# A two-block transformer forward pass: projections that start before their norm factor is known, a rotation by shuffle, and weight splits that stand earlier

## What was changed

1. **Stage 1.** x arrives in the parts of `X_PARTS`, with units 0, 1 and 2 behind the first three. ACT and DVE split x·gain without the factor (`x_high`, `x_low`); jobs 0 to 5 (units 0 to 2 on both tiles) run on that, and their results are multiplied with the factor when a bank is emptied (`value`), then split (`high`, `low`). After job 2 (tile 0) and job 5 (tile 1) the same buffers are overwritten, chunk by chunk, with x·gain·factor (`scaled_value`, `scaled_high`, `scaled_low`), which jobs 6 to 11 read. ACT copies the factor to SBUF (`factor`). The norm's four TensorE steps stand between the products (`between`). POOL instead of DVE adds the second tile's squares, and subtracts no low parts. Five banks serve in place of four.
2. **Layer norm and Fourier mix.** The third tile's squares move from ACT to POOL; the splits of units `dft`+3 to `dft`+5 move up.
3. **Rotation.** `stream_shuffle` on DVE replaces the ten products with `swap`.

```diff
+        X_PARTS = [(0, 0, 2), (0, 2, 4), (0, 4, 8), (1, 0, 8)]
...
+            for part, (ti, lo, hi) in enumerate(X_PARTS):
+                sp.dma_start(h[:, lo:hi, TN * ti:TN * ti + TN], t["x"][:, lo:hi, TN * ti:TN * ti + TN]).then_inc(x_loaded[part], 16)
+                if part < 3:
+                    load_unit(sp, part)
+            for u in range(3, 8):
                 load_unit(sp, u)
...
-            norm1.pool(pool)
+            for c in range(KC):
+                x_squares.dve(pool, KC + c, c % 2, 1, TN)
...
+        QKV_JOBS = [(v, ti) for v0 in (0, 3) for ti in range(2) for v in range(v0, v0 + 3)]
+        QKV_BANKS = 5
...
+        def x_high(act, c, ti):
+            norm1.x_ready(act, c, ti)
+            act.activation(x_part(0, c, ti), norm1.x(c, ti), ACT.Copy, scale=pcol("attn_norm", c)).then_inc(x_hi, 1)
+
+        def x_low(dve, c, ti):
+            dve.wait_ge(x_hi, KC * ti + c + 1)
+            dve.scalar_tensor_tensor(x_part(1, c, ti), norm1.x(c, ti), pcol("attn_norm", c), x_part(0, c, ti).bitcast(F32),
+                                     ALU.mult, ALU.subtract).then_inc(x_lo, 1)
+
+        def scaled_value(dve, c, ti):
...
+            if j >= 2:
+                dve.wait_ge(x_lo, 2 * KC + j - 1)
+            dve.scalar_tensor_tensor(scaled_v[c % 2][:], norm1.x(c, ti), pcol("attn_norm", c), norm1.rs[:, ti, :],
+                                     ALU.mult, ALU.mult).then_inc(x_scaled, 1)
...
+            for c in range(KC):
+                scaled_high(act, c, 0)
+                if c < 5:
+                    norm1.act_square(act, 1, c + 3)
+                if c == 3:
+                    split_hi(act, 3)
+                if c == 6:
+                    split_hi(act, 4)
             norm1.act_root(act, 1)
+            factor(1)
...
+            for c in range(KC):
+                scaled_value(dve, c, 0)
                 if c:
+                    scaled_low(dve, c - 1, 0)
+                if c == 4:
+                    split_lo(dve, 3)
+            scaled_low(dve, KC - 1, 0)
+            split_lo(dve, 4)
             norm1.dve_root(dve, 1)
+            value(3)
...
+                if (j, k) == (1, 6):
+                    norm1.pe_cols(pe, 0, KC)
+                if (j, k) == (2, 3):
+                    norm1.pe_spread(pe, 0)
+                if (j, k) == (5, 2):
                     norm1.pe_cols(pe, 1, 2 * KC)
+                if (j, k) == (6, 0):
                     norm1.pe_spread(pe, 1)
+                if j in (QKV_RAW, QKV_RAW + 3):
+                    pe.wait_ge(x_lo, (2 + j // (QKV_RAW + 3)) * KC + k + 1)
...
+                    if ti == 2:
+                        dst, v = ln_square_of(pool, ti, c)
+                        pool.tensor_tensor(dst, v, v, ALU.mult).then_inc(ln_sq_ready, 1)
...
             split_hi(act, W0["dft"] + 2)
+            split_hi(act, W0["dft"] + 3)
...
                 if j in (3, 8):
-                    split_hi(act, W0["dft"] + (3 if j == 3 else 4))
-            split_hi(act, W0["dft"] + 5)
+                    split_hi(act, W0["dft"] + (4 if j == 3 else 5))
...
             split_lo(dve, W0["dft"] + 2)
+            split_lo(dve, W0["dft"] + 3)
...
-            pe.matmul(bank(6 + ti), swap[:], rt[:, ti, :], start=True, stop=True).then_inc(S["rot_done"], 1)
...
+                dve.stream_shuffle(rr[:, ti, :], rt[:, ti, :], HALVES_SWAPPED).then_inc(S["rot_done"], 1)
                 dve.wait_ge(S["rot_done"], j + 1)
-                dve.tensor_tensor(rr[:, ti, :], bank(6 + ti), rope[:, 1, w], ALU.mult).then_inc(S["rr_ready"], 1)
                 dve.tensor_tensor(rt[:, ti, :], rt[:, ti, :], rope[:, 0, w], ALU.mult).then_inc(S["rt_used"], 1)
+                dve.tensor_tensor(rr[:, ti, :], rr[:, ti, :], rope[:, 1, w], ALU.mult).then_inc(S["rr_ready"], 1)
```

More of the change, by code:

```diff
@@ new lines, in build, with qkv_high, qkv_parts, x_part @@
+        QKV_BANKS = 5
+        def qkv_bank(j):
+            return bank(j % QKV_BANKS)
+        def qkv_high(j):
+            return sum(QKV_JOBS[i][0] != 1 for i in range(j + 1))
+        def qkv_parts(j):
+            v, ti = QKV_JOBS[j]
+            return [part[:, TN * ti:TN * ti + TN] for part in ((kH, kL) if v == 0 else (aH[:, v - 2], aL[:, v - 2]))]
+        def x_part(part, c, ti):
+            return (uL if part else uH)[:, c, TN * ti:TN * ti + TN]
+        def x_high(act, c, ti):
+            norm1.x_ready(act, c, ti)
+            act.activation(x_part(0, c, ti), norm1.x(c, ti), ACT.Copy, scale=pcol("attn_norm", c)).then_inc(x_hi, 1)
@@ L661, in qkv_act, with factor, high @@
-            high(2)
-            act.wait_ge(bias_loaded, 16 * 2)
-            norm1.wait_ready(act, 2 * KC)
+                x_high(act, c, 1)
+                if c == 2:
+                    norm1.act_root(act, 0)
+            def factor(ti):
+                norm1.wait(act, "spread", ti + 1)
+                act.copy(norm1.rs[:, ti, :], bank(norm1.sum_banks[ti])).then_inc(norm_sems["rstd_ready"], 1)
+            def high(j):
+                if QKV_JOBS[j][0] == 1:
+                    return
+                if j < QKV_RAW:
+                    act.wait_ge(qkv_drained, j + 1)
+                    src = raw_v[j % 3 // 2][:]
+                else:
+                    act.wait_ge(qkv_done, j + 1)
+                    src = qkv_bank(j)
+                act.copy(qkv_parts(j)[0], src).then_inc(qkv_hi, 1)
@@ new lines, in qkv_act @@
+            factor(0)
+            norm1.act_square(act, 1, 0)
+            norm1.act_square(act, 1, 1)
+            high(0)
+            norm1.act_square(act, 1, 2)
+            high(2)
+            for c in range(KC):
[6 more added lines that the diff above has]
+                    split_hi(act, 4)
+            norm1.act_root(act, 1)
@@ L667, in qkv_act @@
+            act.activation(ctx0[:], ctx0[:], ACT.Square).then_inc(ctx_step, 1)
+            for j in range(8, 12):
                 high(j)
[L668 to L671, removed]
+                if j == 9:
+                    split_hi(act, 6)
+            split_hi(act, 7)
         def qkv_dve(dve):
             x_squares.start(dve)
+            dve.wait_ge(par_loaded, 16)
@@ L3522, in constants @@
     k["ident"] = np.eye(P, dtype=f)
-    sw = np.zeros((P, P), f)
-    for i in range(P):
-        sw[i ^ 16, i] = 1.0
-    k["swap"] = sw
     th = 2 * np.pi * (np.outer(np.arange(P), np.arange(P)) % P) / P
```

250 lines of the change are left out of this document (130 added, 120 removed).

## The computation

```python
u = rms_norm(x, attn_norm)                   # y = x * rsqrt(mean(x*x) + eps) * gain
x = x + swa_mixer(u, ...)                    # qkv = u @ w_qkv, banded attention with sinks, @ w_o
x = x + squared_relu_mlp(rms_norm(x, mlp_norm), w_up, w_down)
...
# second block, even layer: convolution branch (31 taps, layer norm, pointwise), Fourier branch
u = silu(_layernorm(_dwconv(u, a_conv_w) + a_conv_b, a_ln_g, a_ln_b))
y_b = _fourier_mix(b_val, b_fw) * silu(b_gate)
...
# second block, odd layer: short convolution and window attention on rotated queries and keys
att = _window_attention(_apply_rope(q, cos, sin), _apply_rope(k, cos, sin), v, k_c, v_c, sink)
```

## Baseline

| | us |
|---|---|
| median of 3 runs (2017.2 to 2019.26) | 2017.92 |
| the profiled execution, its own time | 2016.39 |
| its span in the trace | 2014.6 |
| TensorE busy in the span | 1951.1 |
| DVE busy | 1464.9 |
| ACT busy | 895.1 |
| POOL busy | 332.7 |

### One profiled run, no edit

The page is one execution under the profiler, slowest core; times in us unless marked ns, Lnnn a source line. Parts: engine busy times, 40 slices in busy tenths (PEclk is TensorE's granted clock), DMA queues, the critical chain, the costliest instruction groups (busy, mean ns, idle before and its releaser), DMA issues.

```text
span 2014.6 us, 26668 instructions
## 1 busy us (share of the span) xinstructions
PE 1951.1 (97%) x9854; PEld 1608.3 (80%) x9854; DVE 1464.9 (73%) x2538; ACT 895.1 (44%) x1717; POOL 332.7 (17%) x282
## 2 busy tenths in 40 slices
PE   6999999999999999999999999999999999999997
PEld 4877787888887788877788888788877777888785
DVE  7378876778888988878889997674374366777744
ACT  5266553655556543332631243652252245555522
POOL 2034432333332000000300011100020012222200
PEclk9999999999999999999999999999999999999998
DMA  3276861455655555454241166233132210101312
GB/s 124 103 209 189 225 173 42 162 179 188 208 182 180 169 168 157 142 170 136 58 132 41 43 150 160 92 110 146 43 113 69 85 49 27 40 27 43 115 48 94
DMA packets 78945, 241.37 MB, mean 120 GB/s; under 512 B 9312, under 2 KB 22240, under 8 KB 74848
## 3 DMA queue, kind: packets, MB, share of 16 engines
q1 hardware_dynamic: 72096, 192.12, 29.2%
q0 software_dynamic: 4272, 38.75, 8.0%
q10 hardware_dynamic: 2448, 8.79, 1.1%
HBM read 195.63 MB, written 68.16 MB: 131 GB/s over the span
## 4 chain that ended last, share of the span: by engine, by line
PE 84%; DVE 8%; ACT 4%; issue 2%; DMA 1%; POOL 1%; SPq 0%; DVEq 0%; ACTq 0%; POOLq 0%
PE banks L178 25%; PE banks L180 25%; PE banks L179 25%; PE banks L918 3%; PE banks L901 3%; PE banks L934 1%; ACT logits L1111 1%; PE banks L936 1%; DVE wL L173 1%; PE banks L357 1%; DVE mod_junk L2104 1%; DVE logits L987 1%; DVE norm_v L339 1%; DVE x_squares_acc L240 1%; DVE xo L3362 0%
## 5 line engine op out<-in xcount | busy, mean ns | idle before, releaser
L178 PE MATMUL banks<-u2H,wH 128*128 128x512 f32 (+1 forms) x704 | 259.9, 369 | 6.6 <-POOL u2L L440 3.1
L179 PE MATMUL banks<-u2L,wH 128*128 128x512 f32 (+1 forms) x704 | 255.8, 363 | 0.0
L180 PE MATMUL banks<-u2H,wL 128*128 128x512 f32 (+1 forms) x704 | 255.6, 363 | 0.0
L173 DVE TENSOR_TENSOR wL<-raw,wH 128x1024 fp32r<-128x1024 f32 x101 | 125.6, 1244 | 63.6 <-ACT wH L168 63.4
L1142 POOL TENSOR_SCALAR logits<-logits,stat 128x256 f32<-128x256 f32 (+3 forms) x96 | 120.6, 1278 | 264.9 <-DVE stat L1017 264.8
L2508 DVE SCALAR_TENSOR_TENSOR conv_out<-conv_in,par,conv_out 128x1295 f32<-128x1295 f32 x108 | 162.7, 1565 | 0.6
L178 PEld LDWEIGHTS banks<-u2H,wH 128*128 128x128 f32 x704 | 132.9, 189 | 29.9 <-issue 6.5
L180 PEld LDWEIGHTS banks<-u2H,wL 128*128 128x128 f32 x704 | 132.8, 189 | 21.2
L179 PEld LDWEIGHTS banks<-u2L,wH 128*128 128x128 f32 x704 | 133.0, 189 | 19.9 <-issue 0.2
L168 ACT CAST wH<-raw 128x1024 fp32r<-128x1024 f32 x101 | 105.7, 1048 | 73.9 <-DMA raw<-in_wstream 71.9
L178 PE MATMUL banks<-kpH,formH 128*128 128x512 f32 x336 | 131.9, 392 | 4.8 <-DVE hm L2124 2.4
(11 more groups left out here) (428 smaller groups left out, 5130.6 us busy)
## 6 DMA issues: line engine op xcount, KB each, us to landing
raw<-in_wstream SPq DMA_DIRECT2D x101, 512.0 KB, 3.6
mod_w<-in_mod_w SPq DMA_DIRECT2D x48, 512.0 KB, 4.1
hidden_scratch<-hid SPq DMA_DIRECT2D x64, 256.0 KB, 3.7
sraw<-in_sstream SPq DMA_DIRECT2D x28, 512.0 KB, 5.9
sums_scratch<-in_sblocks POOLq DMA_DIRECT2D x12, 1024.0 KB, 11.6
kpR<-hidden_scratch SPq DMA_DIRECT2D x24, 512.0 KB, 5.3
formR<-sums_scratch SPq DMA_DIRECT2D x28, 256.0 KB, 2.7
side_sum<-side_tap POOLq DMA_DIRECT2D x11, 647.5 KB, 5.7
```

Of the source, the lines that this page charges most:

```text
L173: eng.tensor_tensor(wL[:, u % R, :], raw[:, u % R, :], wH[:, u % R, :].bitcast(F32), ALU.subtract)\
L178: first = pe.matmul(out, aH, bH, start=start, stop=False, skip_group_check=more)
L179: pe.matmul(out, aH, bL, start=False, stop=False, skip_group_check=more)
L180: return first, pe.matmul(out, aL, bH, start=False, stop=stop, skip_group_check=more)
```

## A guess before measuring

TensorE, busy for 97% of the span, was taken to bound the kernel. Start 3.7, Fourier stage 5.2 and rotation 8.6 sum to 17.5 us, taking 2017.9 to 2000 us; 8 in 10 range 1995 to 2008.

## On the chip

New time over old: 0.9922, so faster.

The changed kernel takes 2002.67 us (median of four runs, 1996.7 to 2008.41) against 2017.56: a ratio of 0.9922, 95% interval 0.9909 to 0.9935. Run once more unedited it gave 0.9913 [0.99, 0.9927]. That is 15.7 and 17.6 us of the 17.5 forecast (2017.6 times 0.0078, and times 0.0087). The ratio isn't the quotient of the two medians; these lie 14.9 and 18.0 us apart.

The account below looks back on a forecast made before the run.

Parts of the forecast that it names:

- The sum, 17.5 us: Whole kernel: 3.7 us from the start, 5.2 from the Fourier stage and 8.6 from the rotation are saved.
- Rotation, 8.6: Rotation: five query units lose 1.72 us each of permutation products, with VectorE's shuffles hidden; 8.6 us saved.
- up to 2.1 us it is hidden: Rotation: a shuffle of up to 2.1 us keeps VectorE's work for a unit within TensorE's 10.88 us.
- Fourier stage, 5.2: Fourier stage: TensorE's waits for two weight splits (4.0 us) and for zL (1.2 us) go; 5.2 us saved.
- the rival by which the weight wait only moves: Fourier stage: TensorE waits for the twelve-chunk chain's results instead; 4 us stay, 2004 us in all; chance 0.07.
- The start, 3.7: Stage 1: products begin 12.8 us earlier, and the last qkv job comes at 90.6 instead of 94.31; 3.7 us saved.
- The slow opening: Start, from unit 1 at 12.5 us: 13 products at 0.43 us each before the fast ones.
- products at 0.43 after 20 us: Start: a sign in the new profile that the prediction is wrong, TensorE's products 0.43 us apart after 20 us.
- slower than before: First 60 us: TensorE's pauses keep or return it to the low level, 0.43 for 0.23 us a product; chance 0.05.
- the wait at the second spread: Start: TensorE wants tile 1's spread at 54.3 us, the diagonal is done at 56.4; a wait of 2.1 us.
- No holding of VectorE by GpSimd: Start: the two engines don't hold each other as counted, so the start gives 6.7 us, 1997 in all; chance 0.14.
- A longer rescaling: Start: rescaling takes 2.8 us per chunk, so the start gives nothing, 2004 us in all; chance 0.18.

Follow-up runs that it names:

- e_start: The kernel before with the start alone changed, swap still loaded: 2016.25 us, ratio 0.9991 to the kernel before.
- e_fourier: The kernel before with the Fourier stage alone changed (third tile's squares on GpSimd, weight splits moved up): 2012.09 us, ratio 0.9976.
- e_four_w: The kernel before with the Fourier stage's weight splits moved up, third tile's squares left on ScalarE: 2013.63 us, ratio 0.9979.
- e_rot: The kernel before with the rotation alone exchanged (VectorE shuffle for the permutation product, table swap still loaded): 2006.6 us, ratio 0.9952.
- e_fill: The changed kernel with 6 unread TensorE products ahead of the first sum of squares and 14 ahead of the second: 1999.1 us, ratio 0.9917.
- e_shuf4: The changed kernel with each shuffle made four times over, same source and target: 2014.06 us, ratio 0.9982 to the kernel before.
- e_early: The changed kernel with tile 1's squares moved ahead on ScalarE, three before the first factor: ratio 0.9911 to the kernel before.
- e_best: The changed kernel with tile 1's squares, root, inverse and diagonal earlier, first sum of squares and spread later: 1994.91 us, ratio 0.9891.

## Looking back

### Why the prediction was right, and where it wasn't

*The sum, 17.5 us against 15.7 and 17.6 measured.* Right in mechanism and in two of its three terms; the third was twice too large. That the second measurement lands within 0.1 us is luck: the parts by themselves give 16.3, and the interval of that measurement reaches from 14.7 to 20.2.

*Rotation, 8.6.* Right: 8.7 locally, 9.7 [7.3, 12.3] in runs. The shuffle is 0.73 us, as the estimate had it, and VectorE is busy for 7.8 us of a unit (8.1 forecast). The step "up to 2.1 us it is hidden" was too generous, for it summed VectorE's own work and left out its wait for the weight cast. From 14.0 us with four shuffles of 0.77 (start to start) for each of two tiles, one shuffle would need 9.4; the 10.9 of TensorE are reached near 1.5 us. This is an estimate from that one kernel.

*Fourier stage, 5.2.* Right: 5.7 locally where the level stayed high, 4.1 where it fell behind the layer norm's sums, 4.8 [3.0, 6.7] in runs; of the 5.7 the splits are 4.5, the squares 1.2. That fall was in no term of the sum. The rival by which the weight wait only moves didn't happen: no wait of TensorE in the stage.

*The start, 3.7: the mis-sized term.* 1.8 us [0, 3.6] by e_start; 1.5 to 2.2 by the last qkv cast of three profiles, 4.6 in a fourth. The steps themselves held: unit 1 at 12.18 (12.5), the first sum at 23.40 (23.5), the first factor copied at 31.76 (30.6), GpSimd from 32.37 (31.3), the rescaling from 37.53 (36.4), the fifth chunk's square done at 47.96 (47.9; the chunks 2.1 us instead of 2.3), a pause of 3.4 (3.7). Two things were off. The slow opening was 7 products at unit 1, not 13 (that number was one draw: the kernel before has 12, and the same start in e_fourier and e_four_w has 7), so TensorE came early to the first sum and paused 1.3 us there, not 0.2; and behind both sums it fell to the low level, the prediction's own sign of being wrong ("products at 0.43 after 20 us"). The forecast held this as the rival "slower than before", with 0.05, and set it aside because after one 2.85 us pause the first product was at 0.50. e_rot shows the same pause with the low level behind it. The true case lay between: sixteen products at 0.2 extra and a sum at 1.87 are 4.0 us, of which 2.1 cover the wait at the second spread that was forecast, and which is gone. With the pauses filled the cast came at 90.37, so the 1.8 us between 92.38 and 90.6 go with the clock, as far as one profile of e_fill shows it. How much falls is a draw: in e_shuf4, with the changed kernel's start, the level stayed high at the first sum and the cast came at 89.75.

*No holding of VectorE by GpSimd* (the rival of 1997): refuted by e_early's rows. *A longer rescaling:* it was shorter. The Trainium skill says on "SBUF — State Buffer" (SBUF: two separate sides) that an operation of VectorE with two SBUF inputs and one of GpSimd exclude each other for their whole length. The trace agrees (L783: 1.76 within GpSimd's additions, 0.68 without).

*The time, 2000 against 2002.7 and 1999.8.* The two agree within their intervals. Single runs of the same program differ by more, and follow the mean clock: 0.990 to 0.995 in the one set, 0.993 to 0.994 in the other. The profile of 2008.41 us had longer waits too, so the clock isn't shown to be the whole of it.

What stays open is why some pauses lower the level in one run and not in the next. No kernel here varies a pause's length on purpose, but one place does so by itself: near 877 us TensorE waits for VectorE's `hm`, 0.9 to 2.9 us in the fourteen profiles, as a load ahead of it lands. In the six with 0.9 to 1.95 us no low level followed, in the seven with 1.97 to 2.36 us it followed in four, and at 2.89 us it did. There it came with the longer waits; between 1.97 and 2.36 us the length doesn't decide.

### What to carry to other kernels

Give every pause of TensorE that an edit makes two prices, its own length and the slow products that may follow it, and read the second from several profiles, since one that shows no fall proves nothing. Look for slow products behind stretches of small products too, where no wait is listed. When a reduction is moved to another engine, write down what stands between its end and the next step of TensorE in each engine's list: here the diagonal behind the rescaling was next, and only moving additions and diagonal together took the pause away. A slack that hides an operation is the whole cycle between the engines, their waits for one another included, not the sum of one engine's work.

### What the runs showed of the hardware

- VectorE wasn't held by GpSimd where one of its two tensor operands lay in PSUM: in e_early L777 took 0.68 us at 32.97, one of three such between 31.7 and 33.6, of which GpSimd added for 1.61 us; L783, with both in SBUF, took 1.76 right behind it.
- A wait as short as 1.2 to 1.34 us, at the first sum, was followed by the low level in both profiles of the changed kernel and in e_start; in e_shuf4, with 1.1 us at the same place, it wasn't, nor in e_fill, where products filled the wait. The wait alone doesn't tell: at the first sum 1.05 us of small products (128x1) come right behind, and a wait of 1.34 to 1.36 us near 980 us, with full products behind it, was followed by the low level in none of the fourteen profiles.
- The low level came without any wait behind twenty products of 128x1 that took 2.29 us (in five of fourteen profiles, the second of the changed kernel and e_fourier among them).
- The opening of unit 1 had 7 to 14 products 0.43 us apart in different runs of the same instructions (7 in both profiles of the changed kernel, 14 in e_best). The Trainium skill, on "TensorE: Matmul & The Clock Gate" (Part 1: The HAM clock gate), says that this count differs from run to run of one kernel (6, 11 or 14); the traces agree. Four profiles have the start of the kernel before (its own, e_rot, e_fourier, e_four_w), and it opens with 12, 13, 7 and 7 such products.
- A shuffle of 128x512 in f32 took 0.72 to 0.75 us, about as much as a multiplication of that size (0.69).
